# An encoder layer with experts: the first expert's token numbers made in a pass of their own, the counts tabled early, and the fifth tile normalised during the last output product

**Trace summary.** The page is one execution under the profiler, slowest core; times in us unless marked ns, Lnnn a source line. Parts: engine busy times, 40 slices in busy tenths (PEclk is TensorE's granted clock), DMA queues, the critical chain, the costliest instruction groups (busy, mean ns, idle before and its releaser), DMA issues.

```text
span 747.1 us, 12108 instructions
## 1 busy us (share of the span) xinstructions
PE 716.4 (96%) x4436; PEld 618.8 (83%) x4437; DVE 420.5 (56%) x730; ACT 325.3 (44%) x599; POOL 138.4 (19%) x171
## 2 busy tenths in 40 slices
PE   5999999999999977999999999999999999989996
PEld 4987787788788747989988988999999999848885
DVE  5767986894754487324452342444454344467664
ACT  6508659672402244324341331444444334476243
POOL 4475204241001011000000000000000000035320
PEclk9999999999999998999999999999999999999998
DMA  9809924402315188778996595799999999463212
GB/s 315 283 1 312 274 69 154 170 1 73 124 63 217 59 289 292 249 263 309 373 359 239 212 373 190 290 338 352 360 339 335 327 337 367 156 206 128 101 41 85
DMA packets 78162, 168.59 MB, mean 226 GB/s; under 512 B 7581, under 2 KB 19305, under 8 KB 78122
## 3 DMA queue, kind: packets, MB, share of 16 engines
q1 hardware_dynamic: 70128, 141.53, 53.5%
q0 software_dynamic: 4448, 14.62, 6.1%
q10 hardware_dynamic: 3546, 11.91, 4.1%
HBM read 143.99 MB, written 24.05 MB: 225 GB/s over the span
## 4 chain that ended last, share of the span: by engine, by line
PE 91%; DVE 4%; issue 2%; ACT 2%; POOL 0%; ACTq 0%; DMA 0%; POOLq 0%; DVEq 0%
PE bank L762 34%; PE bank L991 33%; PE bank L1000 4%; PE bank L1002 4%; PE bank L1001 4%; PE bank L750 4%; PE bank L742 2%; PE bank L969 2%; PE bank L911 1%; PE bank L1012 1%; PE bank L1009 1%; DVE ring_r L1896 1%; DVE regN L1501 1%; DVE regX_r L1625 1%; PE bank L734 1%
## 5 line engine op out<-in xcount | busy, mean ns | idle before, releaser
L762 PE MATMUL bank<-ring_r,regT_r 128*128 128x512 f32 (+1 forms) x648 | 162.0, 385 | 0.0
L762 PEld LDWEIGHTS bank<-ring_r,regT_r 128*128 128x128 f32 x648 | 117.8, 188 | 24.6 <-issue 2.0
L991 PE MATMUL bank<-regT,ring 128*128 128x128 f32 (+1 forms) x1024 | 126.4, 285 | 3.5 <-issue 3.5
L991 PEld LDWEIGHTS bank<-regT,ring 128*128 128x128 f32 x1024 | 124.4, 195 | 6.0 <-issue 5.7
L991 PE MATMUL bank<-regN,ring 128*128 128x128 f32 (+1 forms) x1024 | 123.2, 281 | 0.2 <-issue 0.2
L991 PEld LDWEIGHTS bank<-regN,ring 128*128 128x128 f32 x1024 | 122.1, 191 | 1.3 <-issue 0.6
L660 POOL DMA_INDIRECT regT<-n_scratch,idsi x15 | 13.8, 920 | 296.6 <-PEq L958 203.4
L762 PE MATMUL bank<-regT_r,ring_r 128*128 128x256 f32 (+1 forms) x256 | 66.3, 348 | 2.2 <-POOL ring_r L625 2.2
L1830 DVE TENSOR_TENSOR regR<-regR,bank 128x256 f32<-128x256 f32 x32 | 13.5, 421 | 93.1 <-ACT regR L1331 92.7
L1331 ACT ACTIVATE regR<-bank 128x320 f32<-128x320 f32 x32 | 13.8, 431 | 96.5 <-PE bank L991 96.5
L762 PEld LDWEIGHTS bank<-regT_r,ring_r 128*128 128x128 f32 x256 | 46.3, 200 | 7.6 <-DVE h_r L1507 2.4
(11 more groups left out here) (325 smaller groups left out, 1228.4 us busy)
## 6 DMA issues: line engine op xcount, KB each, us to landing
ring<-in_w_exp_down SPq DMA_DIRECT2D x16, 2048.0 KB, 15.8
ring<-in_w_exp_gate SPq DMA_DIRECT2D x16, 2048.0 KB, 9.2
ring<-in_w_exp_up SPq DMA_DIRECT2D x16, 2048.0 KB, 16.6
ring<-in_w_in SPq DMA_DIRECT2D x3, 2048.0 KB, 10.3
y_scratch<-zeros SPq DMA_DIRECT2D x4, 1408.0 KB, 12.6
y_scratch<-regN ACTq DMA_DIRECT2D x11, 384.0 KB
h<-in_x_sample SPq DMA_DIRECT2D x8, 512.0 KB, 9.7
y_scratch<-zeros SPq DMA_DIRECT2D x4, 1024.0 KB, 11.5
```

The lines of the kernel that those rows point to most:

```text
L762: q = nc.tensor.matmul(out, a[i], b[j], start=(k == n == 0), stop=(k == len(terms) - 1 and n == 2))
L991: q = nc.tensor.matmul(bank[b][:, col:col + n], slot3(s)[:, k, f * P:(f + 1) * P], moe["xT", par][:, k, 0:n], start=(k == 0), stop=(k == K ...
```

**Timings so far.**

| | before |
|---|---|
| time, median of 3 runs (lowest to highest) | 746.85 us (746.73 to 749.08) |
| time of the profiled execution | 748.87 us |
| its span in the profile | 747.1 us |
| PE busy | 716.4 us, 96% of the span |
| DVE, ACT, POOL busy | 420.5, 325.3, 138.4 us |
| share of PE in the chain that ended last | 91% |

**Computes.**

```python
n = rms_norm(h, g_mix); z = n @ w_in
h = h + concat(rms_norm(rec), rms_norm(sgu)) @ w_out          # the output product
t = rms_norm(h, g_ffn)
g_prob = softmax(t @ w_rg + b_rg); g_idx = argmax(g_prob)      # 4 groups
e_logits = (t @ w_re + b_re)[group g_idx]                      # 4 experts in a group
expert_id, weights = top2(softmax(e_logits)), renormalised * g_top
for e in range(16):
    h = h + gate[:, e] * ((silu(t @ w1[e]) * (t @ w3[e])) @ w2[e])
h = h + sigmoid(rms_norm(h, g_ple) @ w_ple_gate) * (p @ w_ple_proj)
y = rms_norm(h, g_final)
```

**Patch.** The column of `idsi` and `idsi2` that belongs to the first expert is no longer made with the others. DVE takes the first expert's ranks alone, makes one one-hot tensor (`first_place`), PE multiplies it by the token numbers between two of the `embed` products, and DVE converts the result; GpSimd's first pair of gathers waits for that (`first_ids`). The other fifteen follow as before, with two `embed` products ahead of them. The counts go into `table` right after the ranks; the table is cleared on GpSimd at the start; PE and GpSimd wait for the counts (`counted`), PE also for cleared banks (`banks_cleared`), and for the whole table (`routed`) only after the sixteen rounds. On ACT the two `Exp` go behind the copies of the first transposed tokens. In the last output product, DVE normalises a tile between its two additions, and ACT stores it ahead of the next tile's sum of squares.

```diff
         nT_high, ys_high, rec_high, n3T_high = sem("nT_high"), sem("ys_high"), sem("rec_high"), sem("n3T_high")
         route_max, route_exp, chosen, routed = sem("route_max"), sem("route_exp"), sem("chosen"), sem("routed")
         slots_ready = sem("slots_ready")
+        table_clear, counted, banks_cleared = sem("table_clear"), sem("counted"), sem("banks_cleared")
+        first_picked, first_onehot, first_full = sem("first_picked"), sem("first_onehot"), sem("first_full")
+        first_sum, first_ids = sem("first_sum"), sem("first_ids")
         ids_sum, ramp_ready = sem("ids_sum"), sem("ramp_ready")
         turn_go, gather_go = sem("turn_go"), sem("gather_go")
         last_over, store_go = sem("last_over"), sem("store_go")
...
         pick = work[7].rearrange("p (i e) -> p i e", i=NT)
         picks = [work[j].rearrange("p (i e) -> p i e", i=NT) for j in (8, 9)]
         choseb = sb("choseb", [P, NT * NE], BF16)
+        first_pick = tiny(NT)
+        first_place = regR[:, 1664:1664 + NT * CAP // 2].bitcast(BF16).rearrange("p (i s) -> p i s", i=NT)
         nexp, over, incl, excl, base = (tiny(NE) for _ in range(5))
         oq = regR[:, 1600:1600 + 4 * NE].rearrange("p (q e) -> p q e", q=4)
         ojn = regR[:, 1700:1700 + MAX_OVER * NE].rearrange("p (j e) -> p j e", j=MAX_OVER)
...
                            allow_small_or_imprecise_dtypes=True).then_inc(consts, 1)
             nc.gpsimd.iota(iota4[:], pattern=[[1, 4]], base=-4, channel_multiplier=0,
                            allow_small_or_imprecise_dtypes=True).then_inc(consts, 1)
+            nc.gpsimd.memset(table[:], 0).then_inc(table_clear, 1)
+            nc.gpsimd.memset(idsi[:, NE:NE + 1], 0).then_inc(table_clear, 1)
+            nc.gpsimd.memset(idsi2[:, NE:NE + 1], 0).then_inc(table_clear, 1)
             ch = Chain(pool, pool_seq)
             pool.wait_ge(consts, 14)
             pool.wait_ge(half_set, 1)
...
             def count_of(r):
                 return pool.value_load(table[0:1, bass.ds(r + T_COUNT, 1)], min_val=0, max_val=NTOK)
 
-            pool.wait_ge(ids_ready, 1)
-            pool.sem_inc(gather_go, 1)
-            for r in range(2):
+            for r, (there, value) in enumerate(((first_ids, 1), (ids_ready, 1))):
+                pool.wait_ge(there, value)
+                pool.sem_inc(gather_go, 1)
                 nc.gpsimd.indirect_dma_start(moe["xg", r][:, :], None, n2_dram,
                                              bass.IndirectOffsetOnAxis(ap=idsi[:, r:r + 1], axis=0)).then_inc(gathered[r], 16)
-                if r == 0:
-                    pool.wait_ge(ids_ready, 2)
-                    pool.sem_inc(gather_go, 1)
+                pool.wait_ge(there, value + 1)
+                pool.sem_inc(gather_go, 1)
                 nc.gpsimd.indirect_dma_start(moe["xg2", r][:, :], None, n2_dram,
                                              bass.IndirectOffsetOnAxis(ap=idsi2[:, r:r + 1], axis=0)).then_inc(further[r], 16)
-            pool.wait_ge(routed, 1)
+            pool.wait_ge(counted, 1)
             for r in range(2, NE + 1):
                 count = count_of(r)
                 pool.wait_ge(t_full, 3 * (r - 1))
                 gather(r % 2, idsi[:, r:r + 1], idsi2[:, r:r + 1], count)
+            pool.wait_ge(routed, 1)
             more = pool.value_load(table[0:1, T_NUM:T_NUM + 1], min_val=0, max_val=MAX_OVER)
             with pool.If(more > 0):
                 with pool.Fori(0, more) as j:
...
                     q = nc.tensor.matmul(out, w[:], choseb[:, t * NE:(t + 1) * NE], start=(n == 0), stop=(n == len(parts) - 1))
             q.then_inc(filled, 1)
             embed(4, 0, w_pp_early)
+
+            wait_drained(pe, "pT00")
+            pe.wait_ge(first_onehot, 1)
+            for out, part in ((bank[5][:, 4 * NE:4 * NE + 2], slice(0, P)), (bank[5][0:CAP2, 4 * NE + 2:4 * NE + 4], slice(P, CAP))):
+                for t in range(NT):
+                    q = nc.tensor.matmul(out, first_place[:, t, part], tokid[:, t, :], start=(t == 0), stop=(t == NT - 1))
+            q.then_inc(first_full, 1)
             wait_drained(pe, f"route{NT - 1}")
             embed(4, 1, w_pp_early)
+            wait_drained(pe, "pp31")
+            embed(5, 0, w_pp_early)
 
             def all_ids():
 
...
                     further_down(bank[4], par, 0).then_inc(tlo_full, 1)
                     further_down(bank[5], par, 1).then_inc(thi_full, 1)
 
-            wait_drained(pe, "pT00")
             all_ids()
-            wait_drained(pe, "pp31")
-            embed(5, 0, w_pp_early)
             wait_drained(pe, "pp40")
             embed(5, 1, w_pp_early)
             wait_drained(pe, "rank")
...
                     pe.wait_ge(further[0], 16)
                 wait_drained(pe, last_there)
                 first_turn(part)
-            pe.wait_ge(routed, 1)
+            pe.wait_ge(counted, 1)
+            pe.wait_ge(banks_cleared, 5)
 
             def main_round(i, par, first):
                 r = 2 * i + par
...
             with pe.Fori(1, NE // 2) as i:
                 main_round(i, 0, False)
                 main_round(i, 1, False)
+            pe.wait_ge(routed, 1)
             more = pe.value_load(table[0:1, T_NUM:T_NUM + 1], min_val=0, max_val=MAX_OVER)
             with pe.If(more > 0):
                 with pe.Fori(0, more) as j:
...
                     take_turned(i - 1)
                 if i >= 2:
                     take_part(i - 2)
-                sumsq(i, ssum[:, NT + i:NT + i + 1], dve_drained, drain_count[f"out{i}1r"])
                 if i >= 1:
                     store_normed(i - 1)
-            take_part(NT - 2)
+                if i == NT - 1:
+                    take_part(NT - 2)
+                sumsq(i, ssum[:, NT + i:NT + i + 1], dve_drained, drain_count[f"out{i}1r"])
             take_turned(NT - 1)
             take_inputs(0)
             take_part(NT - 1)
...
                 turned(2, 1 - par, r + 1)
                 y_out(r, par, first, None if isinstance(i, int) else 32 * i)
 
-            for name in early_pp[:3]:
+            for name in early_pp:
                 drain(name, pp_sb[2 * int(name[2]) + int(name[3])])
+            for part in range(3):
+                turned(part, 0, 0, bank[(7, 4, 6)[part]])
             act.wait_ge(route_max, 1)
             nc.scalar.activation(gexp, gsh, ACT.Exp).then_inc(route_exp, 1)
             nc.scalar.activation(xe, m2, ACT.Exp).then_inc(route_exp, 1)
-            for name in early_pp[3:]:
-                drain(name, pp_sb[2 * int(name[2]) + int(name[3])])
-            for part in range(3):
-                turned(part, 0, 0, bank[(7, 4, 6)[part]])
             act.wait_ge(slots_ready, 1)
             main_round(0, 0, True)
             main_round(0, 1, False)
...
                 add_out(i, 1, "s")
                 if i >= 1:
                     take_n2T(i - 1)
+                    normalise(1, i - 1, (gB_in, 16), NT + i - 1, rstd)
                 add_out(i, 1, "r")
                 if i >= 2:
                     take_logits(i - 2)
-                if i >= 1:
-                    normalise(1, i - 1, (gB_in, 16), NT + i - 1, rstd)
             take_n2T(NT - 1)
             take_logits(NT - 2)
             normalise(1, NT - 1, (gB_in, 16), 2 * NT - 1, rstd)
...
             wait_full(dve, "rank")
 
             ranks = ps("rank")[:, 0:NT * NE].rearrange("p (i e) -> p i e", i=NT)
+            V.scalar_tensor_tensor(out=first_pick, in0=ranks[:, :, 0], scalar=1.0, in1=choseb[:].rearrange("p (i e) -> p i e", i=NT)[:, :, 0],
+                                   op0=ALU.add, op1=ALU.mult).then_inc(first_picked, 1)
+            dve.wait_ge(first_picked, 1)
+            V.scalar_tensor_tensor(out=first_place, in0=iota[:].unsqueeze(1).to_broadcast([P, NT, CAP]), scalar=1.0,
+                                   in1=first_pick.unsqueeze(2).to_broadcast([P, NT, CAP]), op0=ALU.add, op1=ALU.is_equal).then_inc(first_onehot, 1)
             post(V.tensor_tensor(picks[0], oh1, ranks, ALU.mult))
             link(V.tensor_tensor(picks[1], oh2, ranks, ALU.mult))
             post(V.tensor_reduce(place[0], picks[0], AX.X, ALU.add))
             link(V.tensor_reduce(place[1], picks[1], AX.X, ALU.add))
+
+            dve.wait_ge(first_full, 1)
+            V.tensor_reduce(idsf[:, 0, 0:1], bank[5][:, 4 * NE:4 * NE + 2], AX.X, ALU.add).then_inc(first_sum, 1)
+            V.tensor_reduce(idsf[0:CAP2, 1, 0:1], bank[5][0:CAP2, 4 * NE + 2:4 * NE + 4], AX.X, ALU.add).then_inc(first_sum, 1)
+            dve.wait_ge(table_clear, 3)
+            dve.wait_ge(first_sum, 1)
+            V.tensor_copy(idsi[:, 0:1], idsf[:, 0, 0:1]).then_inc(first_ids, 1)
+            dve.wait_ge(first_sum, 2)
+            V.tensor_copy(idsi2[:, 0:1], idsf[0:CAP2, 1, 0:1]).then_inc(first_ids, 1)
             for a in range(2):
                 V.tensor_tensor(place_of[a], iota[:].unsqueeze(1).to_broadcast([P, NT, CAP]),
```

(17 more changed lines are left out.)

**Forecast.** Kernel bound by PE nearly everywhere, but idle where the change acts. First round 3.0 us earlier plus 1.0 us of clock: 4.0 us, so 742.9 us, range 740.6 to 745.4; faster by over 0.3% at 0.80.

**After the run.** New time over old: 0.9950, so faster.

| | before | after |
|---|---|---|
| time, median of 6 runs each (lowest to highest) | 747.17 us (746.46 to 749.08) | 743.68 us (742.78 to 744.79) |
| ratio, with its 95% interval | | 0.9950 (0.9938 to 0.9962) |
| time of the profiled execution | 748.87 us | 742.91 us |
| its span | 747.1 us | 740.8 us |

The change makes the kernel faster by 0.5%, 3.5 us by the medians. The two profiled executions differ by more, 6.0 us, and part of that has nothing to do with the change: the 48 matmuls of the program's first product took 8.70 us in one and 7.49 in the other, and between 7.33 and 8.70 in the nine profiles of this study, whatever the kernel.

What follows compares the result with a forecast made beforehand.

Steps and rivals of the forecast that it cites:

- the stretch: Where the change acts, PE stands idle: 2.59 us for the first gather, 1.26 us again before the first round.
- The fifth tile: Its normalisation, 1.28 us of DVE, leaves the stretch after the last product; credited 0.8 us, the sixth tile's sum then limiting.
- The first gather: Issued near 275.0 instead of 277.45, landing near 280, or 281 as it overlaps the first expert's weight load's tail.
- the pass: First expert's numbers need one 1.16 us one-hot instead of two and skip the sums all ids share; about 1.6 us.
- The numbers of the other experts and the clearing of the banks: All ids move back by some 1.5 us, with the banks' clearing and slots; banks clear near 280.5.
- The round: The first round of the experts should start near 282.7, 3.0 us earlier.
- The clock: Shorter idle stretch ahead of the first round may keep the clock up: up to 2.5 us, counted as 1.0.
- The sum: Whole kernel: 4.0 us gained, giving 742.9 us.
- The way to the other side: Earlier gather queues behind expert weights; later slots delay the down weights' split, first down products wait about 5 us; about 750.

**Why the prediction was right.**

**The main cause.** The change gains because the first round of the experts starts 3.0 us earlier behind the last output product: 22.1 us instead of 25.1. Three parts make that. The fifth tile's normalisation moved into the last product gives 1.9 us alone (the kernel took 0.9975 of the time before, 0.9965 to 0.9986), with the round 1.5 us nearer to the product. The early counts bring the kernel on to 744.5 us, 0.9 us more, and the first expert's own pass to 743.7, another 0.8; these two steps are within the uncertainty of the runs. The early counts are what makes the pass safe: with PE and GpSimd waiting for the whole table again the kernel took 748.7 us, more than before the change, and the round started 25.7 us behind the product.

**Point by point.**
- That the stretch is bound by waits in which PE stands idle, for the gather and then for the table: right. With the table's wait back, the round started 1.9 us behind the last write of the table, and the gather's earlier rows were worth nothing.
- The fifth tile, forecast at 0.8 us: 1.5 us by the trace. The forecast held that the sixth tile's sum of squares would then limit, and that sum does lie on the chain now (260.36 to 261.39 us, on ACT). But DVE's copy of the transposed tokens and ACT's part of the routing also stood behind the old normalisation, and they came free too: the copy started 1.5 us behind DVE's last addition (at 262.83 us) before, and starts 0.75 us behind it now.
- The first gather, forecast to be issued 2.45 us earlier and to land 1.3 to 2.3 us earlier: issued 3.46 us earlier (1.5 by the fifth tile, 2.0 by the pass, forecast at 1.6), landed 2.17 us earlier. The size was right; the reason given for the loss is half right at best. The prediction gave it to the first expert's weights on the transfer engines. But from the end of the issue to the landing it is 3.55 us in both kernels: the transfer is not slower. What grew is GpSimd's issue, from 1.25 to 2.56 us, while DVE made the one-hots of all experts and the weights were still arriving. Later gathers were issued in 0.95 to 1.00 us beside as much traffic or more, which speaks for the one-hots; no run shows it.
- The numbers of the other experts and the clearing of the banks, forecast to move back by some 1.5 us: 0.8 us, counted from the end of the product; the banks were clear at 278.32 us. The round did not wait for them.
- The round, forecast to start 3.0 us earlier: 3.02 us. That the two agree so closely is luck in part: the issue came 1.0 us earlier than forecast, and 1.3 us of it were lost again in the issue itself.
- The clock, counted with 1.0 us: in size no better than a guess. With the idle gaps of the kernel before filled, the first half of the round takes 7.15 us instead of 10.06, and the kernel gains 0.15% (0.05 to 0.26%), about 1 us, although the filling delayed the round by 0.7 us. With the gaps of both kernels filled the change still gains 2.95 us. So of the 3.5 us some 0.5 is left for the clock, and this difference is within the uncertainty of the runs.
- The sum, 4.0 us forecast, 3.5 us measured (0.38 to 0.62% of 747.2: 2.8 to 4.6 us). By this working the term that was too large is the clock, but the interval doesn't decide it.
- The way to the other side (later slots holding back the split of the down weights) did not come: the slots were ready at 287.57 us, and the down products began right behind the second half of the gate and up products. But the margin shrank. The hidden values that the down products need first were ready at 295.18 us for a start at 296.85, 1.7 us of slack; before it was 297.70 for 303.75, 6.0 us.

The Trainium skill says on the page "SBUF — State Buffer", section "Who interferes with whom", that a VectorE instruction with two SBUF inputs contends with a GpSimd instruction that reads SBUF; to explain why `tensor_tensor` did not stall transfers in a probe, it infers there that generating descriptors does not need the port that `tensor_tensor` takes. The one-hot is a `tensor_tensor` with both inputs in SBUF, and the gather reads its row numbers from SBUF. The first statement fits the 2.56 us against 1.25; the inference is not tested here, since no run parts the reading of the numbers from the making of the descriptors.

On the clock the Trainium skill's page "TensorE: Matmul & The Clock Gate", section "What's actually happening", says that the slow level is the default and that activity releases the fast one. The trace agrees: the granted clock was 0.72 over the first half of the round behind two idle gaps of 2.6 and 1.7 us with transposes between them, and 1.00 where these gaps were filled with products.

**What to carry to other kernels.**

Before an operand is made earlier, list every semaphore that its consumer waits for: here the transposed tokens and the table came within 0.6 us of each other, and the early pass gained nothing until the small part of the table that was needed had a semaphore of its own. Judge such a change by the distance between two marks in the trace, not by the span, when parts of the program far from it vary by as much as the change is worth. And after such a gain look at the next branch: here the values that the down products need first are ready only 1.7 us ahead.

**What the hardware showed that was not expected.**

- GpSimd's indirect gather of 128 rows took 1.25 us to issue, and 2.10 to 2.56 us when DVE made one-hots of 960 columns from two SBUF operands beside it and the last expert weights were arriving; DVE's own times (1.14 to 1.16 us) did not change. Which of the two lengthens the issue is not shown.
- A semaphore raised by GpSimd's program behind an indirect gather came before the gather's issue began: DVE, which waited for it, started at 273.08 us, the issue at 273.27.
- From the last write of the table to the first product that needs a count read from it: 1.8 us before (283.85 to 285.67), 1.9 us with the wait put back. With the counts in the table at 275.13 us, ahead of the transposes, the chain shows 0.4 us between the last copy and the round.
- In the kernel before TensorE stood idle for 2.6 us, transposed for 1.7 us and stood idle for another 1.7 us; behind that the granted clock was 0.72 over 10.06 us, and 0.50, the lower of its two levels, from 286 to 290 us. In the run without the first expert's pass it had fallen already behind the first gap, of 2.60 us: it was 0.50 over the transposes, of which eight took 1.94 us instead of 1.06. In the run that was to hold the one-hots, gaps of 1.2 and 1.8 us around the transposes were followed by 0.81 over 9.03 us. In the kernel after the gaps were 1.4 and 0.8 us, and the clock stayed at 1.00.
